# First two value chunks multiplied in two halves of x, with x in four transfers and its squares on ScalarE

## The diff under test

- `x` comes in four transfers of two tiles each; the second chunk of weights is issued after the second of them, ahead of `x` tiles 4 to 7.
- TensorE takes the first two value chunks in two parts: tiles 0 to 5 of `x` (`OPENING` is 6) for chunk 0 and then chunk 1, tiles 6 and 7 for chunk 0 and then chunk 1. The bias line and the sums stand behind both. The spread stands behind chunk 2, the first two sets of transposes behind chunk 3. Four PSUM banks instead of three hold the first chunks.
- ScalarE squares all eight tiles of `x`; GpSimd adds them in two halves of three additions. The sums are taken over both halves by TensorE, so `sums(0)` has two matmuls for each of its three token tiles instead of one, and VectorE joins nothing.
- ScalarE and VectorE split chunk 1 after tile 5 of `x`, ahead of tiles 6 and 7; VectorE splits chunk 2 ahead of the mean instead of behind it.

```diff
@@ -96,10 +81,11 @@
 OUT_BANKS, DN_BANKS = (1, 6, 7), (6, 7, 4)
 PAIR_BANKS = (2, 4, 0)
 
-V_BANKS = (0, 1, 5) + tuple((g + 1) % 2 for g in range(3, GROUPS))
+V_BANKS = (0, 1, 5, 6) + tuple((g + 1) % 2 for g in range(4, GROUPS))
+OPENING = 6
 TURNED_BANKS = ((2, 3, 4), (5, 6, 7))
 
-POOL_TILES = 5
+FIRST_ADDS = KT - 2
 
 PC_MIX, PC_FFN, PC_VG = 0, 2 * KT, 4 * KT
 PC_CONV = PC_VG + GROUPS
@@ -229,7 +215,8 @@
         valid_sb = sb("valid_sb", [P, 1])
 
 
-        sq_last = ring_w[:, 0:KT - POOL_TILES, 0:XW]
+        squares = [sq[:, 0, :], sq[:, 1, :]] + [ring_w[:, i, 0:XW] for i in range(4)] + [w_r[:, i, 0:XW] for i in range(2)]
+        sq_halves = (sq_sum[:], squares[4])
 
         act_h, act_l = act_s[:, :, 0, :], act_s[:, :, 1, :]
         wr_at = GROUPS * 2 * WIN
@@ -254,7 +241,7 @@
         params_landed = sem("params_landed")
         rows_landed = sem("rows_landed")
         rel_landed = sem("rel_landed")
-        x_landed = [sem(f"x_landed{d}") for d in range(KT)]
+        x_landed = [sem(f"x_landed{d}") for d in range(KT // 2)]
         raw_landed = [sem(f"raw_landed{i}") for i in range(RAW_A + RAW_B)]
         ws_landed = [sem(f"ws_landed{i}") for i in range(4)]
         b_landed = [sem(f"b_landed{i}") for i in range(4)]
@@ -285,7 +272,6 @@
         row_spread = sem("row_spread")
         row_ready = sem("row_ready")
         x_squared = sem("x_squared")
-        sq_joined = sem("sq_joined")
         v_scaled = sem("v_scaled")
         v_turned = sem("v_turned")
         v_gelu = sem("v_gelu")
@@ -405,9 +391,10 @@
 
             load(0)
             sp.dma_start(colp[:], cols).then_inc(params_landed, 16)
-            for d in range(KT):
-                sp.dma_start(h[:, d, :], x_t[d]).then_inc(x_landed[d], 16)
-            load(1)
+            for d in range(KT // 2):
+                sp.dma_start(h[:, 2 * d:2 * d + 2, :], x_t[d]).then_inc(x_landed[d], 16)
+                if d == 1:
+                    load(1)
             sp.dma_start(rowp[:], rows.partition_broadcast(P)).then_inc(rows_landed, 16)
             for c in range(2, CHUNKS):
                 load(c)
@@ -424,13 +411,10 @@
 
                 w = cols_.stop - cols_.start
 
-                made = (POOL_TILES - 1 + (KT - 1) * (n - 1)) if n else 0
-                added_ = (POOL_TILES + KT * (n - 1)) if n else 0
-                for d in range(KT if n else POOL_TILES):
-                    if n == 0:
-                        pool.wait_ge(x_landed[d], 16)
-                    else:
-                        pool.wait_ge(out_free, (n - 1) * KT + d + 1)
+                made = (KT - 1) * (n - 1)
+                added_ = FIRST_ADDS + KT * (n - 1)
+                for d in range(KT):
+                    pool.wait_ge(out_free, (n - 1) * KT + d + 1)
                     x = h[:, d, cols_]
                     if d == 0:
                         pool.tensor_tensor(sq_sum[:, 0:w], x, x, ALU.mult).then_inc(sq_added, 1)
@@ -441,6 +425,18 @@
                     pool.tensor_tensor(sq_sum[:, 0:w], sq_sum[:, 0:w], sq[:, d % 2, 0:w], ALU.add)\
                         .then_inc(sq_added, 1)
 
+            def first_stats():
+
+                for half in range(2):
+                    total = sq_halves[half]
+                    for i in range(1, 4):
+                        d = 4 * half + i
+                        pool.wait_ge(x_squared, d + 1)
+                        if i > 1:
+                            pool.wait_ge(sq_added, 3 * half + i - 1)
+                        so_far = squares[4 * half] if i == 1 else total
+                        pool.tensor_tensor(total[:, 0:XW], so_far, squares[d], ALU.add).then_inc(sq_added, 1)
+
             def root(n):
                 t = len(NORM_TILES[n])
                 pool.wait_ge(powers_ready, 1)
@@ -457,7 +453,7 @@
             pool.dma_start(onehot_sb[:], onehot).then_inc(rel_landed, 16)
             pool.dma_start(masked_sb[:], masked).then_inc(rel_landed, 16)
 
-            stats(0, slice(0, XW))
+            first_stats()
             root(0)
 
             for at, width, first in ((WS_0, P, LEAD), (WS_1, WIN - LEAD, 0), (WS_2, 4, P - 4)):
@@ -605,11 +601,20 @@
             act.activation(half_neg[:], ones[:, 0:HEADS], ACT.Copy, scale=-0.5).then_inc(powers_ready, 1)
             advance(1 - AHEAD)
             act.wait_ge(params_landed, 16)
+
+
+            def square(d):
+                act.activation(squares[d], h[:, d, :], ACT.Square).then_inc(x_squared, 1)
+
             for d in range(KT):
-                act.wait_ge(x_landed[d], 16)
+                act.wait_ge(x_landed[d // 2], 16)
                 spread_hi(0, d, PC_MIX)
-            for d in range(POOL_TILES, KT):
-                act.activation(sq_last[:, d - POOL_TILES, :], h[:, d, :], ACT.Square).then_inc(x_squared, 1)
+                if 3 <= d < OPENING:
+                    square(d - 3)
+                if d == OPENING - 1:
+                    advance(2 - AHEAD)
+            for d in range(OPENING - 3, KT):
+                square(d)
             advance(0)
@@ -890,25 +895,18 @@
             advance(1 - AHEAD)
             dve.wait_ge(params_landed, 16)
             for d in range(KT):
-                dve.wait_ge(x_landed[d], 16)
+                dve.wait_ge(x_landed[d // 2], 16)
                 spread_lo(0, d, PC_MIX)
-
-            for i in range(1, KT - POOL_TILES):
-                dve.wait_ge(x_squared, i + 1)
-                if i >= 2:
-                    dve.wait_ge(sq_joined, i - 1)
-                dve.tensor_tensor(sq_last[:, 0, :], sq_last[:, 0, :], sq_last[:, i, :], ALU.add).then_inc(sq_joined, 1)
-            advance(2 - AHEAD)
-            dve.wait_ge(sq_added, POOL_TILES)
-            dve.wait_ge(sq_joined, KT - POOL_TILES - 1)
-            dve.tensor_tensor(sq_sum[:], sq_sum[:], sq_last[:, 0, :], ALU.add).then_inc(sq_joined, 1)
+                if d == OPENING - 1:
+                    advance(2 - AHEAD)
+            advance(3 - AHEAD)
             means(0)
             advance(0)
             diagonals(0)
             row(0)
             dve.wait_ge(lines_summed, 1)
             dve.wait_ge(rel_landed, 16 * 3)
-            dve.tensor_tensor(line_sb[:], ps[0:HEADS, 6, 0:LINE], masked_sb[:], ALU.add).then_inc(lines_ready, 1)
+            dve.tensor_tensor(line_sb[:], ps[0:HEADS, 4, 0:LINE], masked_sb[:], ALU.add).then_inc(lines_ready, 1)
             dve.wait_ge(rows_landed, 16)
             dve.tensor_scalar(negsink[:], rowp[:, PR_SINK:PR_SINK + HEADS], -1.0, None, ALU.mult)\
                 .then_inc(gains_ready, 1)
@@ -1257,12 +1255,12 @@
 
             def sums(n):
 
-                if n == 0:
-                    pe.wait_ge(sq_joined, KT - POOL_TILES)
-                else:
-                    pe.wait_ge(sq_added, POOL_TILES + KT * n)
+                pe.wait_ge(sq_added, FIRST_ADDS + KT * n)
+                parts = sq_halves if n == 0 else (sq_sum,)
                 for t, at in enumerate(NORM_TILES[n]):
-                    m = pe.matmul(ps[:, SUMS, t:t + 1], sq_sum[:, at:at + P], ones[:, 0:1], start=True, stop=True)
+                    for i, part in enumerate(parts):
+                        m = pe.matmul(ps[:, SUMS, t:t + 1], part[:, at:at + P], ones[:, 0:1], start=i == 0,
+                                      stop=i == len(parts) - 1)
                 m.then_inc(stats_summed, 1)
 
             def spread(n, parts):
@@ -1317,13 +1315,14 @@
                 return pe.matmul(dst, stat_l, mov_h, start=False, stop=stop)
 
 
-            def value_tile(g):
+            def value_tile(g, ks=range(KT)):
                 c = C_V + g
-                pe.wait_ge(lo_split, c + 1)
-                if g >= 3:
-
-                    pe.wait_ge(v_scaled, g - 1 if g >= 5 else g - 2)
-                for k in range(KT):
+                if ks.start == 0:
+                    pe.wait_ge(lo_split, c + 1)
+                    if g >= 4:
+
+                        pe.wait_ge(v_scaled, 2 if g < 6 else g - 1)
+                for k in ks:
                     if g == 0:
                         pe.wait_ge(hn_lo, k + 1)
                     w_hi, w_lo = w_h[:, c % RING, blk(k)], w_l[:, c % RING, blk(k)]
@@ -1331,14 +1330,16 @@
                     pe.matmul(dst, w_hi, hn_h[:, k, :], start=k == 0, stop=False)
                     pe.matmul(dst, w_hi, hn_l[:, k, :], start=False, stop=False)
                     m = pe.matmul(dst, w_lo, hn_h[:, k, :], start=False, stop=k == KT - 1)
-                m.then_inc(chunk_used, 1)
+                if ks.stop == KT:
+                    m.then_inc(chunk_used, 1)
 
             def turn_values(g):
                 j = g // 4
                 pe.wait_ge(v_gelu, g + 1)
+                if g == 0:
+                    pe.wait_ge(lines_ready, 1)
                 if g == 4:
 
-                    pe.wait_ge(lines_ready, 1)
                     pe.wait_ge(row_ready, 1)
                 if g % 4 == 0 and j >= 2:
@@ -1348,18 +1349,24 @@
```

(22 more changed lines are left out.)

## The computation

```python
def rms_norm(x, gain):
    y = x * rsqrt(mean(x * x, axis=-1) + EPS)
    return y * gain

def sgu_mixer(h, w_in, v_gain, w_s, b_s, w_out):      # h = rms_norm(x), 1024 wide
    z = gelu(h @ w_in)                                 # 4096 wide
    u, v = split(z, 2)                                 # 2048 each, v first in the kernel
    v = rms_norm(v, v_gain)
    s = einsum(tril(w_s), v) + b_s                     # 16 groups, chunks of 128 tokens
    return (u * s) @ w_out

# layer 0: h += sgu_mixer(...); h += conv_glu_ffn(...)
# layer 1: h += sliding_window_attention(...); h += conv_glu_ffn(...)
```

## The kernel as it stood

| | us |
|---|---|
| median of 3 runs | 531.29 |
| lowest, highest | 529.24, 547.39 |
| the profiled execution, its slowest core (7) | span 529.0 |
| the other cores of it | 524.8 to 528.2 |
| TensorE busy | 473.5 (90%) |
| VectorE busy | 429.1 (81%) |
| ScalarE busy | 335.2 (63%) |
| GpSimd busy | 231.4 (44%) |

### Its profile

One profiled execution on the slowest core, in us unless ns is written; L12 is line 12 of the kernel. 1 busy time (PEld: TensorE's weight loads), 2 busy tenths in 40 slices (PEclk: granted clock), 3 DMA queues, 4 the chain that ended last, 5 costly groups with the idle time before them and its releaser, 6 DMA issues. The chain is left out here.

```text
span 529.0 us, 8060 instructions; the slowest of 8 cores (524.8 to 529.0 us)
## 1 busy us (share of the span) xinstructions
PE 473.5 (90%) x2810; PEld 404.6 (76%) x2810; DVE 429.1 (81%) x680; ACT 335.2 (63%) x580; POOL 231.4 (44%) x219
## 2 busy tenths in 40 slices
PE   4899998997999999999999599997399989798895
PEld 3799988986999999999999499964275545455563
DVE  4656659999667899999999956778879988888982
ACT  5456676565345788877786244556637976866760
POOL 7200016888432124654656721142100477877840
PEclk9799998998899999999999879998569998888887
DMA  8996876898399988777676547775058999999950
GB/s 186 301 198 191 208 222 171 204 225 208 104 292 285 243 264 236 212 230 222 205 213 203 173 141 237 206 233 160 8 152 245 300 329 262 282 257 269 272 171 21
DMA packets 37387, 112.90 MB, mean 213 GB/s; under 512 B 3993, under 2 KB 11593, under 8 KB 37347
## 3 DMA queue, kind: packets, MB, share of 16 engines
q1 hardware_dynamic: 30384, 106.53, 68.9%
q10 hardware_dynamic: 6835, 5.80, 5.6%
q0 software_dynamic: 128, 0.05, 0.1%
HBM read 110.92 MB, written 1.45 MB: 212 GB/s over the span
## 5 line engine op out<-in xcount | busy, mean ns | idle before, releaser
L845 DVE TENSOR_TENSOR w_l<-raw_a,w_h 128x1024 fp32r<-128x1024 f32 x136 | 164.9, 1235 | 20.9 <-ACT w_h L585 20.8
L585 ACT ACTIVATE w_h<-raw_a 128x1024 fp32r<-128x1024 f32 x136 | 139.7, 1050 | 18.1 <-DMA raw_a<-stream 7.7
L1255 PE MATMUL ps<-hn_s,w_h 128*128 128x392 f32 x480 | 144.2, 369 | 0.3
L1256 PE MATMUL ps<-hn_s,w_l 128*128 128x196 f32 x480 | 121.9, 254 | 0.0
L1255 PE MATMUL ps<-act_s,w_h 128*128 128x392 f32 x304 | 93.9, 378 | 7.3 <-DVE h L888 6.4
L1256 PEld LDWEIGHTS ps<-hn_s,w_l 128*128 128x128 f32 x480 | 92.6, 193 | 0.0
L1255 PEld LDWEIGHTS ps<-hn_s,w_h 128*128 128x128 f32 x480 | 91.1, 190 | 1.5 <-issue 1.0
L845 DVE TENSOR_TENSOR w_l<-raw_b,w_h 128x1024 fp32r<-128x1024 f32 x64 | 83.6, 1333 | 10.5 <-ACT w_h L585 10.4
L1256 PE MATMUL ps<-act_s,w_l 128*128 128x196 f32 x304 | 78.7, 259 | 0.0
L585 ACT ACTIVATE w_h<-raw_b 128x1024 fp32r<-128x1024 f32 x64 | 65.1, 1047 | 4.4 <-PE ps L1317 4.4
L1255 PEld LDWEIGHTS ps<-act_s,w_h 128*128 128x128 f32 x304 | 59.8, 197 | 8.3 <-DVE h L888 6.7
(11 more groups left out here) (180 smaller groups left out, 834.9 us busy)
## 6 DMA issues: line engine op xcount, KB each, us to landing
raw_a<-stream SPq DMA_DIRECT2D x136, 512.0 KB, 5.7
raw_b<-stream SPq DMA_DIRECT2D x64, 512.0 KB, 5.3
ring_w<-ws_t ACTq DMA_DIRECT2D x16, 132.0 KB, 4.2
ring_b<-b_s ACTq DMA_DIRECT2D x16, 98.0 KB, 4.6
rel_lines<-line_sb ACTq DMA_DIRECT2D x1, 1138.5 KB, 17.1
h<-x_t SPq DMA_DIRECT2D x8, 130.0 KB, 5.9
bias<-rel_lines ACTq DMA_DIRECT2D x1, 845.2 KB
out<-h SPq DMA_DIRECT2D x2, 138.0 KB
```

The source lines that it names most:

```text
L585: act.activation(w_h[:, c % RING, :], raw(c), ACT.Copy).then_inc(hi_split, 1)
L845: dve.tensor_tensor(w_l[:, c % RING, :], raw(c), w_h[:, c % RING, :].bitcast(F32), ALU.subtract)\
L1255: pe.matmul(both, stat_h, mov, start=start, stop=False)
L1256: return pe.matmul(both[:, 0], stat_l, mov_h, start=False, stop=stop)
```

## Measured

Change in run time: +0.32%.

| | before | changed |
|---|---|---|
| median of 20 runs each, us | 530.61 | 532.10 |
| lowest, us | 528.95 | 530.46 |
| ratio to before, 95% interval | | 1.0032 [1.0016, 1.0047] |
| the same kernels on another chip | 530.56 (23 runs) | 532.37 (12 runs), 1.0028 [1.0010, 1.0046] |
| slowest core of the profiled execution | 529.0 | 528.9 |

The kernel became slower by 0.3%, some 1.5 us. That is small but clear of noise. Three of the 20 runs before (547.39 to 556.15 us) and one of the changed kernel (556.14 us) were in the chip's slower state, and the ratio leaves them out. A single profiled execution doesn't show the loss in the span of its slowest core (529.0 against 528.9 us), since cores of one execution also drift apart behind the opening, as told at the end. The opening shows it when all eight cores are read together.

A forecast was written before the change was run, and what follows sets the result against it. The first 25 us were taken as bound by arriving x, chunk 1 weights and sums of squares, TensorE busy afterwards. Saved wait and doubled sums nearly cancel, 0 to 1.5 us either way: 530.7 us, between 527.5 and 534.5 us.

The forecast's parts named there:

- the saved wait and the added sums nearly cancel: Opening: the removed wait for the sums offsets their doubling, leaving 0 to 1.5 us either way, 0.3% of the span at most.
- The start of chunk 1: Opening: last x tiles land near 13 us, chunk 1's low part is ready at about 15.9 us, against 16.3 us before.
- The 30 remaining matmuls: TensorE after chunk 1's low part is ready: 30 matmuls at the lower clock's pace take 6.3 us, to 22.2 us.
- The line of biases: TensorE's opening: the prediction has no term for this line and gives it no time.
- The sums: TensorE, behind both chunks: the sums of squares double, from 1.44 us to 2 to 3 us at the lower clock.
- The start of chunk 2: TensorE, after the sums: chunk 2 starts at 23 to 24 us, against 23 us before.
- From the sum to the number: Whole span: from 0 to 1.5 us either way to a forecast of 530.7 us.
- What the opening costs shifts everything behind it: TensorE is solidly busy from 18 us on, so the opening's gain or cost should simply shift all that follows.
- The named way to the other side: Behind chunk 3: late roots make TensorE wait for banks at the lower clock, some 5 us, 536 us; no separate chance given.

## Review

### Why the prediction was wrong

The prediction gave 530.7 us against 531.29 us, a trifle faster, and said that the saved wait and the added sums nearly cancel. The kernel became slower: 532.10 against 530.61 us over 20 runs each, ratio 1.0032 with an interval of 1.0016 to 1.0047. The time lay in the range given (527.5 to 534.5 us) and within 2%, the sign was wrong.

The main cause of the loss is work of TensorE that the change lets fall where nothing hides it. Before, the line of relative biases (0.6 us) lay in a wait ahead of chunk 1. The sums of squares followed it; they were not hidden even then, as the low half of chunk 1 was ready 0.4 us before they began. The change put both behind the two interleaved chunks, where TensorE has no wait. It made the sums twice as many matmuls (1.36 us instead of 0.69 us) and put two sets of transposes together, of which the second waits for a gelu. The waits themselves did not shrink: from its first matmul to chunk 5 TensorE is idle for 2.13 us before and 2.04 us with the change (medians over the cores). Beside the added work a part of the shift is the clock's: 42 of the 120 matmuls up to chunk 5 ran at the pace of the lower clock, 34 before, worth some 0.8 us by an estimate from their spacing; in a second execution of the changed kernel it was 38, or 0.4 us. No run separates this from the rest. With the sums joined on GpSimd, the line back in a wait, the second transposes moved one chunk on and `x` loaded in eight transfers as before, the kernel took 530.02 us against 532.37 us of the changed kernel on the same chip (530.56 us before): the whole loss came back.

Step by step:

- **The start of chunk 1, right.** The prediction had its low half ready at 15.9 us, and its matmuls began at 16.1 us (median over the cores), 2.1 us ahead of before. Of this 1.1 us is the low half being ready earlier (16.08 against 17.17 us); 1.0 us is only that the sums and the wait for them no longer stand in between. Landing early gained nothing: ScalarE splits it only after tiles 4 and 5 of `x`, for the first of which it waited 1.96 us. With the loads of before it waited for the weights instead (1.58 us on the core profiled), and the same matmuls began at 15.6 us.
- **The 30 remaining matmuls, right.** Forecast to 22.2 us at the lower clock, measured to 22.15 us.
- **The line of biases, left out.** The prediction puts it at nothing. Before, its 0.6 us lay in a wait. Now 0.55 us of it stands on the path (22.15 to 22.70 us, medians).
- **The sums, sized too high but placed rightly.** Forecast at 2 to 3 us, measured at 1.36 us up to the start of chunk 2, as TensorE was at the upper clock (2.4 GHz) by then. Joined on GpSimd they took 0.69 us. What they add is 0.67 us, as the 0.69 us of before was on the path too.
- **The start of chunk 2, right as a time, wrong as a comparison. This is the step that failed.** The prediction set 23 to 24 us against 23 us before and concluded that the saved wait and the added sums nearly cancel. Chunk 2 started at 24.06 us against 23.42 us. But the start of before already held the spread of the roots, which the change moves behind chunk 2, and the second transposes were taken as free. From the start of chunk 2 to that of chunk 5 the changed kernel takes 10.83 us, the kernel before 9.74 us: 1.1 us more, of which the moved spread (0.35 us) and the joined transposes with the wait for the second gelu (about half a microsecond), both read on one core, are the parts seen. In full: −2.1 (earlier start) + 0.85 (the matmuls up to the line, 6.0 us with 30 of them, against 5.2 us with 24 and the spread) + 1.9 (line and sums) + 1.1 = +1.7 us, the shift of chunk 5 from 33.16 to 34.89 us. These are differences of medians of one execution each; in another execution of the changed kernel chunk 5 started at 34.5 us.
- **From the sum to the number.** Even by its own sum, 23 to 24 us against 23 us, chunk 2 came later. A forecast of 0 to 1 us slower followed from it; the number given lay 0.6 us on the other side, and no term of the prediction leads to it.
- **What the opening costs shifts everything behind it, right for the medians of these two executions.** The shift was 1.7 us at chunk 5, 1.8 us at the last value eviction and 1.9 us at the end of the spans. On single cores it doesn't always hold, as the last section shows.
- **The named way to the other side, right in kind.** It was a late row of roots that makes TensorE wait behind chunk 3, for banks. A wait came there, for the gelu that needs that row, but TensorE did not fall back to the lower clock for it, and with the joined transposes it cost about 0.5 us, not 5 us.

The interleaving itself is not at fault. With the order of before put back, and the loads and squares left as changed, the kernel took 536.34 us, 1.0117 of before: on the core read, chunk 0 then waits to 17.5 us for the tiles of `x` that VectorE splits behind chunk 1, and the sums wait for the squares to 20.6 us. So the change made these inputs later, hid that by interleaving, and paid with TensorE's own work.

What stays open is the share of each piece. The line alone, the transposes alone and the squares on ScalarE alone were not tried. The sums joined alone brought the ratio to 1.0026, the loads of before alone to 1.0021, the three pieces of TensorE together (sums joined, line back in a wait, second transposes one chunk on) to 1.0016, against 1.0032 and 1.0028 of the changed kernel: the intervals overlap. The mean of the eight spans, against that of before on the same chip, separates them better: +1.0 us for the changed kernel and for the sums joined alone, +0.8 us for the loads alone, 0.0 us for the three pieces of TensorE, −0.8 us for all four, with standard errors of 0.15 to 0.3 us. So the typical core's loss goes with the three pieces. The loads have little part alone; that putting them back on top of the three brings another 0.8 us compares runs of two chips, and was not settled.

### What to carry to other kernels

Before starting a stage earlier, list what the engine does ahead of it, and ask of each piece whether it ends before the last input comes. What does is free there, and must find another wait when this one goes (the line of biases, 0.55 us). What doesn't is on the path already, and moving it gains nothing while making it larger costs (the sums, 0.67 us more). Count the waits of the whole stretch and not only the one that vanishes: here 2.13 us of idle time became 2.04 us. Count both sides of a comparison up to a point where they have done the same work; a moved piece otherwise stands in one of them only. Landing an input earlier gains nothing while the engine that takes it in waits for another input first.

### What the runs showed of the hardware

The opening's pace differs from core to core. The 30 matmuls took 3.8 us on one core of the changed kernel and 6.5 us on others of the same execution, as TensorE came to the upper clock at different moments (six of the eight cores took 6.1 us or more). The Trainium skill says in "TensorE: Matmul & The Clock Gate", section "What's actually happening", that the same kernel shows different counts of matmuls at the lower clock from run to run. Here it is so among the cores of one execution: of the 120 matmuls of the first five chunks 14 to 45 took the 0.42 us or more of the lower clock.

Such a difference need not last. The core that took 3.8 us was 2.0 us ahead of the median of the eight when VectorE split chunk 10 (near 46 us), and 0.2 us ahead when it split chunk 40 (near 150 us).

Cores also drift apart behind the opening. The same changed kernel in another execution had cores from 526.4 to 532.5 us. Core 3, the slowest, was 1.2 us behind the median of the eight near 80 us, 4.7 us behind near 149 us and 5.3 us behind at the end. Two stretches of it, in the columns stretch (us), length, busy us and count of PE, PEld, DVE, ACT and POOL, granted clock, share of the DMA engines, GB/s:

```profile
112.00:120.00 8.00, 7.68 (x43) 7.65 (x44) 6.82 (x13) 4.49 (x12) 5.98 (x6) 0.79 0.78 171
...
132.00:142.00 10.00, 7.31 (x31) 7.26 (x31) 8.69 (x16) 6.05 (x14) 6.65 (x8) 0.66 0.39 132
```

Core 1 of the same execution, 526.5 us:

```profile
112.00:120.00 8.00, 7.12 (x48) 6.47 (x47) 7.37 (x13) 6.50 (x15) 6.66 (x9) 1.00 0.94 234
...
132.00:142.00 10.00, 10.00 (x60) 9.99 (x61) 7.06 (x12) 5.04 (x11) 6.40 (x8) 0.83 0.12 48
```

The granted clock is 0.79 and 0.66 where the other core has 1.00 and 0.83. Over the whole span it is 0.950 on both, and TensorE of core 3 is also idle for 2.69 of the 10 us of its second stretch, so how much of the drift is the clock's is not shown. A difference of 1.5 us in a time that is the slowest of eight cores is thus read more surely from the mean of the spans over many runs and from the starts of the same work on all cores.
